# Two gate-row tiles of a gated memory leave PSUM on ScalarE (ACT) instead of VectorE (DVE)

### What is the reference?

```python
def prep(h):
    aq, ai, ag, aff, afb, bqk, bv, bo, bg = jnp.split(h @ w_in, split_idx, axis=-1)
    ...
    gates = bg.astype(f32).reshape(Bn, T, 4, H_B) + gate_b.astype(f32)
    ig_b = gates[:, :, 0::2]
    logf_b = jax.nn.log_sigmoid(gates[:, :, 1::2])
...
oa_c, oa_l = bidirectional_prefix(hgrn2_chunk_scan, ha_c, ha_l, s0_a)
ob_c, ob_l = bidirectional_prefix(mlstm_chunk_scan, hb_c, hb_l, s0_b)
```

### Which lines change?

In step 3 ACT adds the bias to the gate rows on their way out of PSUM, one tile at a time, after its exponentials for step 4 (`decays(i + 1)`). DVE no longer reads these two banks; where it did, behind its factors for step 4, it waits until ACT has read both, and goes on with `rows_c`.

```diff
                 if i < 3:
                     hg_block(7 + 2 * i)
+                elif i == 3:
+                    for part, rows in enumerate((rows_a, rows_b)):
+                        act.wait_ge(sem("ml_gates"), part + 1)
+                        nc.scalar.activation(rows, ps[0:ROWS, FILL_BANK[("rows", part)], :], ACT.Identity,
+                                             bias=gate_bias[0:ROWS, part:part + 1]).then_inc(sem("ml_gates_read"), 1)
                 elif i == 4:
                     act.wait_ge(sem("exp_input"), 2)
...
-            R = slice(0, ROWS)
-
             def rows_from_gates():
-                dve.wait_ge(sem("ml_gates"), 1)
-                tell(V.tensor_scalar(rows_a, ps[R, FILL_BANK[("rows", 0)], :], gate_bias[R, 0:1], None, ALU.add), sem("ml_gates_read"))
-                dve.wait_ge(sem("ml_gates"), 2)
-                tell(V.tensor_scalar(rows_b, ps[R, FILL_BANK[("rows", 1)], :], gate_bias[R, 1:2], None, ALU.add), sem("ml_gates_read"))
+                dve.wait_ge(sem("ml_gates_read"), 2)
                 do(V.tensor_scalar(rows_c, rows_b, -1.0, None, ALU.mult))
                 tell(V.tensor_tensor(rows_c, rows_c, rows_b, ALU.max), sem("exp_input"))
```

### What does the profiler show before the change?

The page is one execution under the profiler, slowest core; times in us unless marked ns, Lnnn a source line. Parts: engine busy times, 40 slices in busy tenths (PEclk is TensorE's granted clock), DMA queues, the critical chain, the costliest instruction groups (busy, mean ns, idle before and its releaser), DMA issues.

```text
span 2903.1 us, 33867 instructions
## 1 busy us (share of the span) xinstructions
PE 2493.0 (86%) x13694; PEld 1334.6 (46%) x13694; DVE 818.3 (28%) x1716; ACT 446.0 (15%) x843; POOL 201.6 (7%) x265
## 2 busy tenths in 40 slices
PE   6998997899999997899999877767699988777776
PEld 4454555444444444444476433232287844333222
DVE  3155637410020045300134211111167652111111
ACT  1032222110010013200101100000133421000001
POOL 3122111200010010000010000000000020000000
PEclk9999998999999999999999998888899989888888
DMA  8576569254454442243653899999941357999997
GB/s 277 205 247 234 205 249 333 95 187 133 141 196 145 159 156 94 93 161 130 246 185 120 335 416 414 406 418 420 369 143 44 93 212 303 413 414 412 412 417 319
DMA packets 265448, 722.15 MB, mean 249 GB/s; under 512 B 15312, under 2 KB 149104, under 8 KB 211952
## 3 DMA queue, kind: packets, MB, share of 16 engines
q1 hardware_dynamic: 252352, 692.10, 63.1%
q0 software_dynamic: 12976, 28.31, 2.9%
HBM read 719.17 MB, written 1.18 MB: 248 GB/s over the span
## 4 chain that ended last, share of the span: by engine, by line
PE 67%; DMA 20%; DVE 6%; SPq 3%; issue 2%; ACT 2%; POOL 0%; DVEq 0%; ACTq 0%; POOLq 0%
PE ps L933 24%; DMA ring<-in_moe_w_up 17%; PE ps L1557 10%; PE ps L1046 8%; PE ps L958 5%; PE ps L1150 4%; PE ps L1132 3%; SPq L575 3%; PE ps L1104 2%; PE ps L1671 2%; DMA ring<-in_ada_w 1%; PE ps L969 1%; PE ps L938 1%; ACT hT L1798 1%; PE ps L1545 1%
## 5 line engine op out<-in xcount | busy, mean ns | idle before, releaser
L933 PE MATMUL ps<-ring,hT 128*128 128x512 f32 x1632 | 725.9, 599 | 17.7 <-ACT hT L1798 12.2
L933 PEld LDWEIGHTS ps<-ring,hT 128*128 128x128 f32 x1632 | 308.7, 192 | 386.0 <-issue 367.6
L1557 PE MATMUL ps<-arena 128*32 128x512 f32 x1536 | 285.2, 719 | 154.7 <-DMA ring<-in_moe_w_up 151.0
L1557 PE MATMUL ps<-ring,arena 128*32 128x512 f32 x512 | 284.5, 719 | 0.0
L1046 PE MATMUL ps<-ring,arena 128*128 128x512 f32 x528 | 232.2, 592 | 2.4 <-ACT arena L1888 2.4
L1557 PEld LDWEIGHTS ps<-arena 128*32 128x32 f32 x1536 | 72.6, 128 | 342.1 <-issue 244.6
L2406 DVE SCALAR_TENSOR_TENSOR arena<-ps,arena 128x256 f32<-128x256 f32 x66 | 28.1, 425 | 579.0 <-ACT arena L1884 578.8
L958 PE MATMUL ps<-hT,ring 128*128 128x256 f32 x768 | 172.3, 386 | 2.5 <-ACT hT L1798 1.5
L958 PEld LDWEIGHTS ps<-hT,ring 128*128 128x128 f32 x768 | 148.3, 194 | 24.3 <-ACT hT L1798 2.3
L1046 PEld LDWEIGHTS ps<-ring,arena 128*128 128x128 f32 x528 | 100.1, 190 | 127.7 <-issue 127.7
L1580 PE MATMUL ps<-ring,arena 128*32 128x512 f32 x1024 | 130.9, 656 | 22.1 <-ACT arena L2189 22.1
(11 more groups left out here) (538 smaller groups left out, 2381.5 us busy)
## 6 DMA issues: line engine op xcount, KB each, us to landing
ring<-in_moe_w_down SPq DMA_DIRECT2D x128, 1024.0 KB, 16.3
ring<-in_ada_w SPq DMA_DIRECT2D x48, 2048.0 KB, 12.4
arena<-in_moe_w_gate SPq DMA_DIRECT2D x96, 1024.0 KB, 11.6
arena<-in_moe_w_up SPq DMA_DIRECT2D x96, 1024.0 KB, 9.8
ring<-in_ffn_w_in SPq DMA_DIRECT2D x66, 1024.0 KB, 9.2
ring<-in_ffn_w_out SPq DMA_DIRECT2D x33, 1024.0 KB, 4.9
ring<-in_moe_w_gate SPq DMA_DIRECT2D x32, 1024.0 KB, 15.6
ring<-in_moe_w_up SPq DMA_DIRECT2D x32, 1024.0 KB, 17.6
```

The costliest lines, as they stand in the source:

```text
L933: m = pe.matmul(o3, lhsT_of(k), ring[:, a:a + 2, k * EH:(k + 1) * EH], start=start and k == 0, stop=stop and k == KC - 1)
L1557: m = pe.matmul(ps[a * CAP:(a + 1) * CAP, 6, :].rearrange("p (u c) -> p u c", u=2), x_slots[:, k, a * CAP:(a + 1) * CAP], slot_pair(gate_s ...
```

### How fast was the old version?

| | before |
|---|---|
| time, median of 3 runs | 2905.18 us (2900.77 to 2911.56) |
| the profiled execution | 2904.9 us, span 2903.1 us |
| granted TensorE clock, mean of the profiled span | 0.941 |
| PE busy | 2493.0 us (86%) |
| DVE busy | 818.3 us (28%) |
| ACT busy | 446.0 us (15%) |
| chain that ended last, by engine | PE 67%, DMA 20%, DVE 6%, ACT 2% |

### What was expected?

PE was taken to set the pace in step 3, stopped there by a buffer. With its outputs 12.1 us earlier and that gain kept, the forecast was 2893 us, 0.4% less, with a range of 2885 to 2901.

### What happened to the run time?

Run time stayed within half a per cent, down by 0.3%.

The changed kernel takes 2892.36 us (median of 10 runs, 2888.10 to 2897.26); the kernel before took 2902.03 us in the runs beside it. The ratio is 0.997, with a 95% interval of 0.9957 to 0.9982: faster by 0.3%, or by about 9 us (5 to 12.5 us).

What follows compares the result with a forecast made beforehand.

Steps and rivals of the forecast that it cites:

- the wait: Step 3: PE's updates end at 253.58 us, gate rows 1 start at 263.26; in between PE waits for DVE's read.
- the 12.1 us in step 3: PE reaches step 3's outputs at 264.3 us instead of 276.33, 12.1 us earlier.
- The slower restart: Gate rows 1 in step 3: 16 matmuls take 9.46 us instead of 7.06, PE restarting at a lower clock.
- the 12 us: After step 3: the 12 us gained there should stay, because the next weight loads move up with PE.
- the slower end that the prediction named: Loads don't move up; PE idles longer and restarts at the lower clock in two places, 2.4 us each: about 2910 us.

### Why was the prediction right?

**The main cause.** Gate rows 1 are written into the PSUM bank of gate rows 0, and in step 3 of the scan PE (TensorE) could not start them until DVE (VectorE), busy with 15 chunk states and five factor instructions, had read gate rows 0, which it began only at 262.47 us. PE stood still for 9.73 us, and its next 16 matmuls took 9.46 us instead of 7.06. Now ACT (ScalarE) reads gate rows 0 at 251.47, before PE is done with the updates, and both losses are gone: 9.73 + 2.40 = 12.13 us. PE's row for gate rows 1, the first of before, the second of after:

```profile
263.26 9.46 PE L1160 MATMUL ps<-hT,arena 128*36 128x512 f32 x16 [9.73 <-DVE arena L2559]
```

```profile
253.10 7.06 PE L1160 MATMUL ps<-hT,arena 128*36 128x512 f32 x16
```

In the traces PE reaches the outputs of the step 12.56 us earlier, of which it had 0.36 when it entered the stretch, so 12.20 in the stretch. The kernel became faster by 0.3% (ratio 0.997, 0.9957 to 0.9982).

**The number.** The prediction forecast 2893 us: 12.1 less than 2905.18, the median of the three runs known then. The kernel measured 2892.36, but that this is so close is partly luck. In ten runs the kernel before has a median of 2902.03, so the base was 3.15 us too high, and the difference of the medians, 9.7 us, is 2.4 less than forecast; the two nearly cancel. What it had right is the wait, the place where it ends and the 12.1 us in step 3, measured as 12.20.

**The place of the read and not the engine.** The prediction put the gain down to when the bank comes free. That held three ways: with DVE reading gate rows 0 early, in a pause that it had anyway, the kernel took 0.9965 of the time before (0.9945 to 0.9985); with gate rows 1 in another bank and DVE's reads left late, 0.9972 (0.9955 to 0.9989); with ACT reading at DVE's old time, 1.0011 (0.9994 to 1.0028), with PE standing still for 9.71 us. The first two differ from the change by less than their intervals, so these runs don't say that ACT's way is the best of the three. Its timeline has one advantage: with both reads on ACT, the last conditioning group doesn't wait 0.89 us.

**The slower restart.** The prediction took 2.4 us from PE's lower clock after the stop. The profile by stretches of the kernel before shows it (span, time, then busy times of PE, its weight loads, DVE, ACT and GpSimd, granted clock, DMA share, GB/s):

```profile
253.00:264.00 11.00, 1.27 (x21) 0.54 (x15) 8.85 (x21) 0.00 (x0) 2.83 (x5) 0.72 0.56 199
264.00:269.00 5.00, 5.00 (x8) 1.14 (x7) 0.00 (x0) 0.00 (x0) 0.00 (x0) 0.59 0.00 0
269.00:274.00 5.00, 5.00 (x61) 2.09 (x63) 1.13 (x2) 0.00 (x0) 0.00 (x0) 1.00 0.01 3
```

After, the same stretch has no stop and the full clock throughout:

```profile
253.00:258.00 5.00, 5.00 (x20) 1.39 (x13) 4.28 (x13) 0.00 (x0) 1.47 (x3) 1.00 0.89 315
258.00:264.00 6.00, 6.00 (x136) 3.92 (x133) 5.33 (x12) 1.97 (x2) 0.71 (x2) 1.00 0.36 106
```

A granted clock of 0.59 is a mix of the two levels, 1.2 and 2.4 GHz, and PE's weight loads of before show the step between them, with starts 0.85 us apart and then 0.43:

```profile
266.69 0.18 PEld L1160 LDWEIGHTS ps<-hT,arena 128*36 128x36 f32 x1 [0.67 <-issue]
267.54 0.18 PEld L1160 LDWEIGHTS ps<-hT,arena 128*36 128x36 f32 x1 [0.67 <-issue]
268.27 0.11 PEld L1160 LDWEIGHTS ps<-hT,arena 128*36 128x36 f32 x1 [0.55 <-issue]
268.70 0.11 PEld L1160 LDWEIGHTS ps<-hT,arena 128*36 128x36 f32 x1 [0.32 <-issue]
269.13 0.11 PEld L1160 LDWEIGHTS ps<-hT,arena 128*36 128x36 f32 x1 [0.32 <-issue]
```

The Trainium skill, "TensorE: Matmul & The Clock Gate", Part 1, says that the gate which follows TensorE's activity passes the full clock or half of it, and no step between; the two spacings agree.

The 2.40 us are the price in this trace and no constant: with ACT reading at DVE's old time, PE stood still as long, and the same 16 products took 8.96 us, 1.90 more than at the full clock.

**ACT had the time.** The prediction gave ACT about 0.74 us for a tile and nobody waiting for it; a tile took 0.68 us. No table load stands between the last exponential at 250.81 and the first read at 251.47. The Trainium skill, "ScalarE: Activation LUTs", under "Table sets: the hidden batching unit", says that identity lies in every set of tables; the trace agrees for the set that the exponentials had in place. The Trainium skill, same page, under "What ACT_TABLE_LOAD costs", gives about 280 ns + 0.833 ns an element for an activation with a bias read from memory, by which 512 elements would be an estimated 0.71 us, against 0.68 measured.

**Whether the 12 us stay.** The prediction kept all of them. The reason given was that the next weights are sent for when a product frees their slot, so that they move up with PE. That is borne out: they did, and the slower end that the prediction named, loads that stay where they were, did not come. Of the queue's rows for the same four loads the first is of before, the second of after:

```profile
274.69 26.67 SPq L509 DMA_DIRECT2D ring<-in_ada_w  x4
```

```profile
262.13 26.67 SPq L509 DMA_DIRECT2D ring<-in_ada_w  x4
```

The first load of the row went out 12.56 us earlier. The later load of projection weights that stood in the chain came 10.45 us earlier (358.98 against 369.43) and took 9.17 us against 9.20; in both traces it went out 0.06 us behind the end of the product before it, at 358.92 after the change:

```profile
351.84 7.08 PE ps L1150 x16
358.98 9.17 DMA ring<-in_ab_w_in
```

That nothing is given back behind is not settled. What the prediction did not have are small losses and gains on the way. Here are PE's rows after the change, in steps 4 to 6:

```profile
290.54 2.58 PE L1104 MATMUL ps<-ring,cond 128*1 128x128 f32 x64 [2.38 <-DVE arena L2551]
...
328.60 1.93 PE L1104 MATMUL ps<-ring,cond 128*1 128x128 f32 x64 [0.45 <-DMA ring<-in_ada_w]
...
368.19 7.13 PE L1150 MATMUL ps<-ring,hT 128*128 128x512 f32 x16 [2.60 <-DMA ring<-in_ab_w_in]
```

and the rows of before that answer to the first and the third:

```profile
303.10 1.93 PE L1104 MATMUL ps<-ring,cond 128*1 128x128 f32 x64 [2.38 <-DVE arena L2546]
...
378.67 9.86 PE L1150 MATMUL ps<-ring,hT 128*128 128x512 f32 x16 [2.62 <-DMA ring<-in_ab_w_in]
```

After the change PE waits 0.45 us for a load that it had not waited for, and restarts slowly at 290.54; before, it restarted slowly at 378.67 (2.73 us more for the same products). Between these two traces the lead is 10.45 us at the start of the load of projection weights, and 13.96 when the first feed-forward's long run of products begins (544.78 before, 530.82 after):

```profile
544.78 34.34 PE ps L933 x80
```

```profile
530.82 34.34 PE ps L933 x80
```

At the end the spans differ by 12.6 us. The medians differ by 9.7 us and the interval of the ratio reaches from 5 to 12.5 us, so the 12.2 us of the stretch lie inside it, at its edge. The two other kernels that free the bank early reach the outputs 11.13 us earlier in the stretch, and by their ratios they gained about 10 us (DVE reading early) and 8 us (another bank), with intervals that hold the 11.13 too. Whether 2 or 3 us are given back on the average stays open: one trace of each kernel can't tell that from the differences in the clock, and single runs of one kernel lie up to 24 us apart (2890.59 to 2914.60 in the later runs of the kernel before).

### What carries over to other kernels?

When PE stands still in a place where its operands are long there, ask which bank its result goes to and who reads that bank out; then look at what stands ahead of that read in the reader's own order of work. The cure is to read where a reader is free as the product ends, on whichever engine that is, or to give the product another bank; moving the read to another engine at the same moment was worth nothing here. The Trainium skill, "Perfetto Trace Analysis", section "Matmuls", asks for products that rotate through PSUM banks so that reading one out overlaps the next; here they rotated through two banks and PE still stood still for 9.73 us, so two banks in turn were not enough where the read stood late in its engine's order of work.

### What did the runs show of the hardware?

Two pauses of PE of nearly the same length, at the same place in the program, ended differently: after 2.62 us of waiting for weights the 16 products took 9.86 us in the kernel before, with a granted clock of 0.57 from 379 to 385 us, and after 2.60 us they took 7.13 us in the changed kernel, at 1.00 from 368 to 374 us. In the three other kernels the wait there was 2.85 us (DVE reading early), 2.97 (ACT reading late) and 2.72 (another bank), and the products took 8.83, 8.83 and 7.13. In step 4 PE waits 2.38 us for DVE in all five traces: the 64 products behind it took 1.93 us in the kernel before, with ACT reading late and with another bank, 2.58 in the changed kernel and 3.42 with DVE reading early. So what a short pause costs beyond its own length can't be read from one trace.

The table load for ACT's next sigmoids moved too. Before, it began at 279.53, behind the wait for the outputs, and the sigmoid followed at 280.83; with the reads on ACT, early or late, it ran right behind the second of them (at 260.90 in the changed kernel, 1.28 us), and the sigmoid followed the outputs directly, at 266.93. That brought next to nothing: ACT then stood still for 1.29 us until PE had turned the keys that it copies next (at 269.51), and the scan of step 4's decays started 4.31 us after the scores (272.14 and 267.83), against 4.39 us before (284.79 and 280.40).
